# Conditioning projection split over two places of a layer, normalisation and the mLSTM's gates inside the input projection

## The edit

* Only the first four slices of the conditioning (rows `sh_a`, `sc_a`) are computed at a layer's head. The other eight are computed as 16 chunks of 256 columns, two within each of the first eight units of the mLSTM, in two buffers that lie in `HT`. The rows go to spare columns of `PR` (`late_row`). Column transposes for the second half and the gate broadcasts follow after the third barrier.
* The input projection takes its slices in the order 2, 3, 4, 5, 6, 0, 1. The gate chain (softplus, cumulative sums, units, scan, exponentials) and all of the normalisation and rotary are done between its tiles. The barrier comes after both.
* The masks `cm` of the mLSTM now lie in `X`. So `X` is spilled at a layer's head too, and read back (`x_home`) in the tail of the mix.
* `state_m` is loaded at the head and not with the caches.

The diff, cut to its core:

```diff
+IN_ORDER = (2, 3, 4, 5, 6, 0, 1)
+DIAGS = {(2, 0): (0, 1), (2, 1): (2, 3), (2, 2): (4, 5), (2, 3): (6, 7), (3, 0): (8,), (3, 1): (9,)}
+ADA_FIRST = 4
+ADA_CHUNK = 256
...
+        WA = [HT[:, i * KD * ADA_CHUNK:(i + 1) * KD * ADA_CHUNK].rearrange("p (k n) -> p k n", k=KD) for i in range(2)]
-        cm = HT.rearrange("p (d t h s) -> p d t h s", d=2, t=NT, h=4)
+        cm = AR[:, A_X:A_X + NT * D].rearrange("p (d t h s) -> p d t h s", d=2, t=NT, h=4)
...
@@ TensorE
-                for n in range(ADA_SLICES):
+                for n in range(ADA_FIRST):
...
-                for v, vec in enumerate((0, 1, 3, 4)):
+                for v in range(2):
...
-                for vec in (2, 5):
-                    for c in range(2):
-                        for half in range(2):
-                            ps = S.open(pe)
...
                         V.close(ins)
+                        for u in DIAGS.get((n, t), ()):
+                            dg_t.next(pe)
+                            ps = V.open(pe)
+                            V.close(pe.matmul(ps[:, :].rearrange("p (h s) -> p h s", h=4), ones, dg[u % 2],
+                                              start=True, stop=True))
                     wi_read[-1].append(V.filled.n)
+                    if n == 1:
+                        lf_t.next(pe)
+                        ps = V.open(pe)
...
+                def late_chunk(i):
+                    ac_t[i % 2].next(pe)
+                    ps = S.open(pe)[0:2, 0:ADA_CHUNK]
+                    for k in range(KD):
+                        pe.matmul(ps, conds[:, k, :], WA[i % 2][:, k, :], start=(k == 0), stop=False)
+                    S.close(pe.matmul(ps, ones[0:1, 0:2], BA[i % 2], start=False, stop=True))
+                    chunk_read[-1].append(S.filled.n)
...
                     a_turned[u] = S.filled.n
+                    if u < 8:
+                        late_chunk(2 * u)
                     if u >= 1:
                         values(u - 1)
...
                     if u + 2 < len(au):
                         key_products(u + 2)
+                    if u < 8:
+                        late_chunk(2 * u + 1)
...
                 barrier()
+                ps = V.open(pe)
+                for v in range(2):
+                    for k in range(KD):
+                        ins = pe.transpose(ps[...], late_row(3 + v, k * P, P), ident[0:2, 0:2])
+                V.close(ins)
+                for vec in (2, 5):
...
@@ VectorE, after each tile (n, t) of the projection
+                        for u in DIAGS.get((n, t), ()):
+                            row_tops(u)
+                        if (n, t) == (1, 0):
+                            v.drain()
+                            forget_signs()
+                        if (n, t) == (1, 3):
+                            log_forget()
+                        if (n, t) == (1, NT - 1):
+                            input_gates()
+                        if (n, t) == (3, 3):
+                            scan()
+                        if n == 3:
+                            b_squares(t)
...
+                        if n == 4:
+                            if t == 0:
+                                reciprocals(0, 10)
+                            scaled(t, BQ, 0, 10, R_GB)
+                            if t in (1, 2):
+                                roped(t, BQ, B_GROUPS, 16, C_RB, btmp)
+                        if n == 5:
+                            c_squares(t)
+                            if t < 2:
+                                roped(t + 3, BQ, B_GROUPS, 16, C_RB, btmp)
...
+                        if n == 6:
+                            if t == 0:
+                                reciprocals(10, 26)
+                            scaled(t, CQ, 10, 26, R_GC)
+                            if t > 0:
+                                roped(t, CQ, C_GROUPS, 8, C_RC, ctmp)
+                            v.drain().then_inc(qk_ready, 1)
...
                 v.drain().then_inc(head_squares, 1)
+                modulation(1)
...
@@ ScalarE, within the projection, after the high part of slice n
+                    if n == 2:
+                        sg_t.next(a)
+                        a.activation(lft[:, :], lft[:, :], ACT.Exp)
...
+                    if n == 5:
+                        gs_t.next(a)
+                        a.activation(groot[:, :, 0:10], gss[:, :, 0:10], ACT.Sqrt, bias=eps, scale=1.0 / 64)\
+                            .then_inc(group_roots, 1)
+                        ma_t.next(a)
+                        a.activation(args[:, 0:160], args[:, 0:160], ACT.Exp).then_inc(ml_exps, 1)
+                        for u in range(len(au)):
+                            key_weights(u)
...
@@ SP
-                for n in range(3 if layer else 2, ADA_SLICES):
+                for n in range(3 if layer else 2, ADA_FIRST):
                     load(io["w_ada"][layer, n], KD * 512)
+                if layer == 0:
+                    sp.wait_ge(setup_in, 16 * 3)
+                sp.dma_start(io["x"], X).then_inc(x_spilled, 16)
                 for n in range(IN_SLICES):
                     if n < 2:
-                        sp.wait_ge(*slice_read[n_slice[0] - 3 + n])
+                        sp.wait_ge(*slice_read[n_slice[0] - 1])
...
+                sp.wait_ge(phase_done, 3 * (ph + 2))
+                for i in range(16):
+                    if i >= 2:
+                        sp.wait_ge(sca_filled, chunk_read[layer][i - 2])
+                    n, c0 = ADA_FIRST + i // 2, i % 2 * ADA_CHUNK
+                    sp.dma_start(WA[i % 2], io["w_ada"][layer, n].rearrange("p (k n) -> p k n", k=KD)[:, :, c0:c0 + ADA_CHUNK])\
+                        .then_inc(chunk_in[i % 2], 16)
+                    sp.dma_start(BA[i % 2], io["b_ada"][layer:layer + 1, n * 512 + c0:n * 512 + c0 + ADA_CHUNK])\
+                        .then_inc(chunk_in[i % 2], 16)
...
                 for n in range(2):
                     load(io["w_out"][layer, n], KD * 512)
+                sp.dma_start(X, io["x"]).then_inc(x_home, 16)
```

More of the change, by code:

```diff
@@ L756, in _ @@
                 barrier()
+                ps = V.open(pe)
+                for v in range(2):
+                    for k in range(KD):
+                        ins = pe.transpose(ps[:, (v * KD + k) * 2:(v * KD + k) * 2 + 2], late_row(3 + v, k * P, P),
+                                           ident[0:2, 0:2])
+                V.close(ins)
+                for vec in (2, 5):
+                    for c in range(2):
+                        for half in range(2):
+                            ps = S.open(pe)
+                            S.close(pe.matmul(ps[:, :], CON[0:2, C_SEL + c * P:C_SEL + (c + 1) * P],
+                                              late_row(vec, half * 512, 512), start=True, stop=True))
+                loop_base["late", layer] = S.filled.n
                 for t in range(NT):
@@ L945, in _, with modulation @@
             for layer in range(DEPTH):
-                v.wait_ge(vectors_in, 48 * (layer + 1))
-                for n in range(ADA_SLICES):
+                v.wait_ge(vectors_in, 64 * (layer + 1))
+                def modulation(w):
+                    ps = V.take(v)
+                    cols = ps[:, 0:32].rearrange("p (v k c) -> p v k c", v=2, c=2)
+                    v.tensor_copy(mod[:, 2 * w, :, :], cols[:, 0])
+                    V.give(v.scalar_tensor_tensor(mod[:, 2 * w + 1, :, :], cols[:, 1], 1.0,
+                                                  ngain[:, w, :].unsqueeze(2).broadcast_to([P, KD, 2]), ALU.add, ALU.mult))
+                    v.drain().then_inc(mod_ready, 1)
+                for n in range(ADA_FIRST):
                     ps = V.take(v)
@@ L951, in _ @@
                 v.drain().then_inc(ada_rows, 1)
[L952 to L959 removed]
+                modulation(0)
                 normed()
@@ L1294, in _ @@
                 job = 0
+                v.wait_ge(x_home, 16 * (layer + 1))
                 for n in range(2):
```

352 lines of the change are left out of this document (180 added, 172 removed).

## The program it belongs to

```python
def latent_layer(x, c, p, ...):
    sh_a, sc_a, g_a, sh_f, sc_f, g_f = jnp.split(silu(c) @ p['w_ada'] + p['b_ada'], 6)
    h = rms_norm(x, p['norm_gain'][0]) * (1.0 + sc_a) + sh_a
    aq, ak, av, ao, ag, bq, bk, bv, cq, ck, cv = split(h @ p['w_in'] + p['b_in'])
    # B and C: q and k RMS-normalised per head (bq bk: 64 wide, cq ck: 32 wide), then rotary
    # A, per chunk, head and direction; i, f = input gate, log_sigmoid(forget gate)
    #   b = cumsum(f); dmat = where(tri, b[j] - b[s] + i[s], -inf)
    #   m_row = max(b + m, dmat.max(-1)); weights = exp(dmat - m_row); state C, n, m carried on
    x = x + g_a * (concat(outs) @ p['w_out'])
    h = rms_norm(x, p['norm_gain'][1]) * (1.0 + sc_f) + sh_f
    return x + g_f * peer_ffn(h, ...)
```

## Where the time went without the edit

| | before |
|---|---|
| median of 3 runs (lowest to highest) | 5111.53 us (5108.65 to 5111.7) |
| profiled execution | 5127.66 us |
| its span, first to last instruction | 5125.9 us |
| mean granted TensorE clock, share of full | 0.948 |
| TensorE busy | 4845.4 us (95%) |
| VectorE busy | 2876.2 us (56%) |
| ScalarE busy | 1603.8 us (31%) |
| GpSimd busy | 1215.6 us (24%) |
| DMA | 812.58 MB, mean 159 GB/s |

### Its profile

The page is one execution under the profiler, slowest core; times in us unless marked ns, Lnnn a source line. Parts: engine busy times, 40 slices in busy tenths (PEclk is TensorE's granted clock), DMA queues, the critical chain, the costliest instruction groups (busy, mean ns, idle before and its releaser), DMA issues.

```text
span 5125.9 us, 71348 instructions
## 1 busy us (share of the span) xinstructions
PE 4845.4 (95%) x27494; PEld 4208.9 (82%) x27494; DVE 2876.2 (56%) x7110; ACT 1603.8 (31%) x2520; POOL 1215.6 (24%) x772
## 2 busy tenths in 40 slices
PE   8968799999999999999999687999999999999998
PEld 2955569999999988888739465799999999888887
DVE  1367524884555337777622774258935552377776
ACT  1134122333444322222221341323334443222222
POOL 0000001332222257422100000023332223573221
PEclk8968699999999999999999587999999999999999
DMA  7100111333334479888651001123334344788885
GB/s 268 60 8 1 75 54 66 120 120 140 146 145 165 165 240 307 297 296 294 219 226 60 8 1 75 54 74 122 120 136 165 134 156 169 262 298 302 296 293 201
DMA packets 275009, 812.58 MB, mean 159 GB/s; under 512 B 32008, under 2 KB 100104, under 8 KB 265224
## 3 DMA queue, kind: packets, MB, share of 16 engines
q1 hardware_dynamic: 190604, 525.10, 29.1%
q0 software_dynamic: 45056, 134.38, 7.7%
q10 hardware_dynamic: 39168, 151.01, 7.6%
HBM read 650.47 MB, written 159.91 MB: 158 GB/s over the span
## 4 chain that ended last, share of the span: by engine, by line
PE 92%; DVE 4%; DVEq 2%; ACT 1%; DMA 1%; issue 1%; SPq 0%; POOL 0%; ACTq 0%
PE sbank L491 12%; PE sbank L489 12%; PE sbank L490 12%; PE sbank L875 5%; PE sbank L878 5%; PE sbank L881 5%; PE vbank L881 4%; PE vbank L875 4%; PE vbank L878 4%; PE sbank L856 4%; PE vbank L515 3%; PE vbank L777 3%; DVE AR L921 2%; PE vbank L555 2%; PE vbank L554 2%; PE vbank L556 2%
## 5 line engine op out<-in xcount | busy, mean ns | idle before, releaser
L1757 POOL TENSOR_TENSOR UL<-AR,UH 128x1024 fp32r<-128x1024 f32 x256 | 624.0, 2438 | 3091.0 <-ACT UH L1529 3091.0
L489 PE MATMUL sbank<-HTH,UH 128*128 128x320 f32 x4096 | 1273.4, 311 | 15.1 <-POOL UL L1757 15.1
L490 PE MATMUL sbank<-HTL,UH 128*128 128x320 f32 x4096 | 1267.6, 309 | 0.0
L491 PE MATMUL sbank<-HTH,UL 128*128 128x320 f32 x4096 | 1267.4, 309 | 0.0
L489 PEld LDWEIGHTS sbank<-HTH,UH 128*128 128x128 f32 x4096 | 771.0, 188 | 15.5 <-issue 15.5
L490 PEld LDWEIGHTS sbank<-HTL,UH 128*128 128x128 f32 x4096 | 771.0, 188 | 0.0
L491 PEld LDWEIGHTS sbank<-HTH,UL 128*128 128x128 f32 x4096 | 770.6, 188 | 0.0
L1432 DVE TENSOR_SCALAR AR<-CON,AR 128x128 f32<-128x128 f32 x1024 | 323.0, 315 | 569.2 <-PE sbank L856 568.9
L1539 ACT ACTIVATE AR<-sbank 128x320 f32<-128x320 f32 x512 | 224.3, 438 | 1161.5 <-PE sbank L491 1161.3
L1720 ACT ACTIVATE VH<-AR 128x1024 fp32r<-128x1024 f32 x256 | 271.1, 1060 | 962.4 <-PE vbank L881 961.6
L1751 POOL DMA_INDIRECT AR<-in_v,AR x256 | 341.1, 1332 | 668.5 <-DVE AR L1325 629.2
(11 more groups left out here) (226 smaller groups left out, 7271.3 us busy)
## 6 DMA issues: line engine op xcount, KB each, us to landing
AR<-in_u SPq DMA_DIRECT2D x256, 512.0 KB, 3.2
AR<-in_v SPq DMA_DIRECT2D x256, 512.0 KB, 4.7
hidden<-AR ACTq DMA_DIRECT2D x256, 320.0 KB, 2.2
gates<-AR ACTq DMA_DIRECT2D x16, 4096.0 KB, 12.4
AR<-gates SPq DMA_DIRECT2D x64, 1024.0 KB, 8.5
AR<-hidden SPq DMA_DIRECT2D x256, 256.0 KB, 6.8
AR<-in_w_ada SPq DMA_DIRECT2D x24, 2048.0 KB, 8.9
AR<-in_w_in SPq DMA_DIRECT2D x14, 1472.0 KB, 6.1
```

What stands on the lines that cost most here:

```text
L489: pe.matmul(ps, UH[:, b, k, :], HTH[:, k, cols], start=(k == 0), stop=False)
L490: pe.matmul(ps, UH[:, b, k, :], HTL[:, k, cols], start=False, stop=False)
L491: ins = pe.matmul(ps, UL[:, b, k, :], HTH[:, k, cols], start=False, stop=(k == KD - 1))
L1757: g.tensor_tensor(UL[:, b % 2, :, :], UR[b % 2], UH[:, b % 2, :, :].bitcast(F32), ALU.subtract)\
```

## Expected

TensorE, with 92% of the chain, was taken as the bound. Per layer, head 67.1 or 65.1, projection 22 and gate chain 37.6, minus mLSTM 52, gave 147.4 together; 5127.7 less that and 16.1 is 4964 us, range 4930 to 5030.

## On the chip

Change in run time: -2.7%.

The changed kernel takes **4981.4 us** (median of 4 runs, 4968.95 to 4997.75) beside 5111.61 for the kernel before in the same set: ratio **0.9734, 95% interval 0.971 to 0.9758**, faster. The forecast was 4964 in a range of 4930 to 5030. The profiled execution took 4987.61 us. The four runs follow the granted clock of TensorE: 4968.95 at 0.975, 4975.19 at 0.974, 4987.61 at 0.971, 4997.75 at 0.968.

What follows compares the result with a forecast made beforehand.

Steps and rivals of the forecast that it cites:

- less 16.1: Last step of the sum: takes off the 16.1 us by which the profiled execution lay above the median 5111.53.
- Head: Layer's head: eight conditioning slices (54.6 us) and the gate broadcasts leave; 67.1 us gained in layer 0, 65.1 in layer 1.
- mLSTM: mLSTM stage: 16 chunks at 3.8 us, units' own part 3.1; 102.5 us against 58.0 before, charged at 52 per layer.
- The chunk's DMA: mLSTM: a chunk's load lands in 5 to 6 us within the 7.0 available, so it is hidden.
- Rival B: mLSTM: chunks land late, a unit takes 12.8 us instead of 10.8, 32 in all: 4996 us; chance 0.17.
- Projection: Normalisation and rotary under the projection: 22 us gained per layer, TensorE idle only at n=2, n=5, n=6.
- Gate chain: From barrier to the mLSTM's first transposes: 40.6 us before, 3 left, 37.6 gained per layer.
- Tail: Layer's tail: column transposes, broadcasts and x reload lie under existing waits and cost nothing; 16 us if TensorE's idle time were gone.
- Attention: Attention, no change booked: its clock moves by itself (0.90 and 0.82), some 10 us either way, allowed for in the range.
- A: mLSTM: clock stays at 1.2 GHz, stage 187 us, 129 more per layer, about 5118 us in all; chance 0.06.
- C: mLSTM: clock mixed; at 0.82 15 us more per layer, 4994; at 0.7 36 more, 5036; chance 0.17.
- E: The change doesn't do what it says, such as a spill holding up w_in, 9 us per layer: 4982; chance 0.05.

## Review

### Why the prediction was right, point by point

* **The bound and the sum.** Summed against the profile, 147.4 us were forecast and 140.05 measured. With the attention left out it is closer still, 149.8 measured, but that is partly luck: head, projection and gate chain gave 13.1 us more than forecast, mLSTM and tail 10.7 less. Of the median's miss of 17.4 us, 7.3 is this; the other 10 is the step "less 16.1". The profiled execution of before lay 16 us above its median, that of after 6 above its own. Most runs of before in the later sets fall into two groups, such as 5108.77 to 5111.62 (clock 0.952) and 5123.86 to 5126.75 (0.948 and 0.949), and the profile belonged to the upper one; an offset that belongs to one execution's clock is not carried over to another kernel.
* **Head: 67.1 and 65.1 forecast, 71.3 and 65.9 measured.** Right. The spill did not hold up `w_in`: TensorE waits for no transfer of it. The conditioning shows 64 records a layer, and the projection starts at 62.3 us. The 4.2 us that layer 0 gave beyond the forecast are not the slices': with all twelve back at the head it was 120.4, still 3.8 below the kernel before. Where they come from is open.
* **mLSTM: +52 forecast, +54.0 and +56.3 measured, out of errors that cancel.** A chunk took 4.07 us, not 3.8. A unit's own part took some 4.5 to 5.0, not 3.1: halving's 6.02 us at the full clock was the failed step. The matmuls did not halve: a median record of the values took 275 ns where it had been 417 in the kernel before, and a transpose 273 where it had been 421. TensorE also waited 0.77 us for VectorE in the unit below; the rest isn't divided further. So eight units took 104.6 us in layer 0, from the first transposes to those of the ninth unit, where 86 were booked. Against that stood two terms. Two units without chunks and the stage's start and end were booked at 16, and 6.9 remained behind the eighth unit (the start and the first landing lie in the first, which took 15.3). And 7.5 us stood for stretches at the low level: there was one only in the stage's first 7 us, inside the first unit. (In the runs with dense matmuls or a burst in the attention another appears late in the stage, 0.79 over the 8 us from 480 in the run with the burst ahead of unit 4, and the mLSTM takes 114.) In order of time, one unit (start, duration):

```profile
416.94 0.66 PE L762 MATMUL sbank<-CON,AR 128*128 128x128 f32 x4
417.52 3.61 PE L743 MATMUL sbank<-AR,SM 128*2 128x256 f32 x16
421.07 0.59 PE L744 MATMUL sbank<-AR,CON 1*2 1x256 f32 x2
421.58 1.11 PE L752 MATMUL vbank<-AR 128*128 128x65 f32 x8
...
425.34 0.71 PE L727 MATMUL vbank<-AR 64*128 64x128 f32 x4 [0.77 <-DVE AR L961]
425.98 3.62 PE L743 MATMUL sbank<-AR,SM 128*2 128x256 f32 x16
...
430.04 0.33 PE L762 MATMUL sbank<-CON,AR 128*128 128x128 f32 x1
```

  From 416.94 to 430.04 is 13.1 us, of which two chunks are 8.1.
* **The chunk's DMA: forecast hidden, and it was.** The traffic of the stage:

```profile
DMA packets 16825, 17.03 MB, mean 136 GB/s; under 512 B 290, under 2 KB 16818, under 8 KB 16818
```

  And TensorE's only wait for a transfer in it (us in total, times, longest):

```profile
PEld sbank L743 <- DMA AR<-in_b_ada: 3.1, 1, 3.1
```

  That is the first chunk. Nearly all packets are of about 1 KB, and the stage moved 151 GB/s at a DMA share of 0.49, that is 308 GB/s of full share, where the head, with long runs, gives 330 at 0.80, 412, and the head of before 287 at 0.78, 368. The direction of the Trainium skill's sentence on transfers under 2 KB (Perfetto Trace Analysis, DMA Optimizations) is borne out, with a sixth to a quarter of the rate lost; its price here is nothing, as the transfers had the time. Rival B is out.
* **Projection: -22 forecast, -26.9 and -24.2 measured.** In layer 0 the barrier's end came 121.2 us after the start of slice n=2, against 121 forecast, with TensorE idle near the named places. What was mis-sized is the term of 16 us for the 65 transposes: they took 10.2, at clock 0.86, and 11.1 in layer 1.'s 3.03 us for 13 was a row at the low clock, 0.50.
* **Gate chain: 37.6 forecast, 38.2 and 38.0 measured.** Right.
* **Tail: nothing forecast, 2.0 and 2.4 measured.** It is not the broadcasts: with all slices at the head and the same transposes and broadcasts in its tail, the stage took 120.9 and 120.8, within 0.3 of before. What differs is TensorE's wait for VectorE at the barrier ahead of the column transposes, 4.6 us here and 2.5 there (layer 0).
* **Attention: no change forecast, +15.0 and -5.7 measured.** The range had allowed 10 either way, and the sum, 9.3, is within it. The same instructions took between 130.6 and 152.1 us in the profiles of this study. That the clock falls in the first units is seen in all whose clock is shown here; why it comes back after 20 us in one execution and 60 in another is open.
* **The rivals.** A (low clock in the mLSTM) is out at 0.97; the Trainium skill's sentence on transposes (TensorE: Matmul & The Clock Gate, Part 4), from which I took that low stretches stay, had no effect in units where chunks stand beside the transposes. Here the measurement even speaks against it. The 65 transposes that follow the projection's barrier begin after 7.07 us of idle time on TensorE, at clock 0.50; with nothing between them but transposes the clock rose at 232 us:

```profile
232.00:239.00 7.00, 6.37 (x54) 5.49 (x52) 0.00 (x0) 6.96 (x18) 0.00 (x0) 1.00 0.29 88
```

  C too is out for the mLSTM, but its mechanism is what the attention does. E did not occur; that the median came out at its 4982 is chance.

What no step of the prediction asked is whether moving the eight slices brings anything: I booked 54.6 us gained at the head and 52 lost in the mLSTM without seeing that the two are the same work. What stayed of the gain credited to the head was the transposes and broadcasts; all the rest came from VectorE's two stages going under TensorE's.

### What to carry to other kernels

Moving work of the bounding engine within the chain gave nothing here, however cold or idle the place looked. What gave was putting another engine's stage, or small work of this one, under a wait: some 127 us from VectorE's two stages and 16 from transposes and broadcasts, and none from the split. Price a row at the clock at which it was taken, and don't halve it for the full clock: 6.02 us became 4.5 to 5.0. Compare stages, not totals, where the clock of an untouched stage moves by 20 us. Four dense matmuls in a stage of small ones can steady that clock, and where they stand matters.

### What the runs showed of the hardware

* TensorE stayed at its 1.2 GHz level while busy 10.00 of every 10 us: from 250 to 300 us in the changed kernel's attention, and in the mLSTM without chunks (0.59 with 54.03 of 55.20 us busy). Four matmuls of 128 rows by 512 columns, 5.6 us, ahead of the attention's unit 4 brought the upper level back for the rest of the stage; ahead of unit 2 it fell once more, for some 3 us, and after sixteen before the stage it fell at 252 us, 6 us into it. Matmuls with two stationary columns and 128 rows, the chunks, held it at 0.97.
* 65 transposes and nothing else brought the clock from 0.50 to 1.00, some 3 us after the first.
* VectorE's additions and subtractions with both operands in SBUF took up to 7.39 us instead of 1.21, and 4.44 instead of 0.68, beside a GpSimd instruction, and ended just after it; those with one in PSUM kept 0.685. GpSimd took 6.57 us for a low part that VectorE does in 3.2.
* ScalarE is nearly free in the projection (28.80 of 121.20 us busy); it could take VectorE's squares. That wasn't tried.
